# Dilated prompt attention run as a pipeline over its 24 tiles, with direct strided loads and stores and unnormalised results; the merge of heads fused with the turning of its rows

## What was changed

The copies by residue, the copies back, the scratch tensors of both and the separate turning stage are gone. The attention loads its rows directly with strided transfers, through rings of 4 slots for q and k and 6 for v, loads two masks once, and stores strided rows directly. A tile whose previous key block is wholly masked works on one block of 128 keys instead of two: 13 of the 24 tiles. The previous keys and their turned form are kept from the tile before and not loaded or turned again. Each engine runs over a skewed loop: TensorE turns the exponentials of tile t-2, turns q and k of tile t+1, scores tile t, and multiplies tile t-2 by v. A column of ones beside v gives the sum of the exponentials; the results are stored unnormalised, with that sum and the negated maximum in two extra columns, and no logarithm is taken there. The merge weights them, divides by the weighted sum, and goes on at once to turn each tile on TensorE and split it, with tanh of all gates taken at the start.

In the diff, removed lines of the attention and of the old merge are left out; they stand in the listing above.

```diff
+OW = HA * (DA + 2)
...
+def dilated_prompt(nc, tag, qk, z, mask, ident, out):
...
+    RQ, RV, RK, RS, RO, LAG = 4, 6, 3, 3, 4, 2
+    group = lambda f: f // PT
+
+    def has_prev(f):
+        g, n = f // PT, f % PT
+        return n > 0 if g == 0 else (n % 2 == 1 if g == 1 else False)
+
+    def rows(ap, f):
+
+        g, n = f // PT, f % PT
+        if g == 0:
+            return [(slice(0, P), ap[n * P:(n + 1) * P])]
+        v = ap.rearrange("(m r) c -> r m c", r=DIL[g][1])
+        if g == 1:
+            return [(slice(0, P), v[n // 2, n % 2 * P:(n % 2 + 1) * P])]
+        return [(slice(64 * a, 64 * a + 64), v[2 * n + a]) for a in range(2)]
+
+    parts = lambda f: 2 if group(f) == 2 else 1
+    blocks = lambda f: 2 if has_prev(f) else 1
...
+                for f in range(TF):
+                    g = group(f)
+                    col = lambda at: slice(at + g * AW, at + (g + 1) * AW)
+                    if f >= RQ:
+                        sp.wait_ge(qk_turned, f - RQ + 1)
+                    for a, at in enumerate((0, QA)):
+                        for p, r in rows(qk[0:SEQ, col(at)], f):
+                            sp.dma_start(qk_r[p, f % RQ, a], r).then_inc(qk_in[f % RQ], 16)
+                    if f == 0:
+                        sp.wait_ge(ones_set, 1)
+                    if f >= RV:
+                        sp.wait_ge(pv_done, f - RV + 2)
+                    for p, r in rows(z[0:SEQ, col(OFF_VA)], f):
+                        sp.dma_start(v_r[p, f % RV, :, 0:DA], r.rearrange("t (h d) -> t h d", d=DA)).then_inc(v_in[f % RV], 16)
...
+                for f in range(TF):
+                    pool.wait_ge(o_copied, f + 1)
+                    for p, r in rows(out[group(f)][0:SEQ], f):
+                        pool.dma_start(r, ot[p, f % RO].rearrange("p h d -> p (h d)")).then_inc(stored[f % RO], 16)
...
+                def turn_qk(f):
+                    pe.wait_ge(qk_in[f % RQ], used_slots(f, RQ, 2))
+                    if f:
+                        pe.wait_ge(qk_copied, f)
+                    for a in range(2):
+                        for pair in range(2):
+                            last = T(psT[:, 2 * a + pair], qk_r[:, f % RQ, a, pair * P:(pair + 1) * P], ident)
+                    last.then_inc(qk_turned, 1)
+
+                def score(f):
                     pe.wait_ge(qk_copied, f + 1)
+                    if f >= 2:
+                        pe.wait_ge(masked, f - 1)
+                    ends = {}
                     for pair in range(2):
...
+                        for blk in range(2 - blocks(f), 2):
+                            keys = kT[:, (f - 1 + blk) % RK, pair]
+                            for b in range(2):
+                                half = slice(DA * b, DA * b + DA)
+                                ends[b] = M(psS[:, f % 2, b, pair, blk * P:(blk + 1) * P], qT[half, f % 2, pair], keys[half], start=True, stop=True)
+                    for b in range(2):
+                        ends[b].then_inc(scored, 1)
+
+                def turn_p(f):
+                    pe.wait_ge(p_ready, f + 1)
+                    for n in range(blocks(f)):
+                        b = first_block[f] + n
+                        if b >= 2:
+                            wait_block(pe, b - 2)
+                        at = (2 - blocks(f) + n) * P
+                        for h in range(HA):
+                            last = T(psP[:, b % 2, h], s[:, f % RS, h, at:at + P], ident)
+                        last.then_inc(p_turned, 1)
+
+                def product(f):
+                    pe.wait_ge(v_in[f % RV], used_slots(f, RV, 1))
+                    if f:
+                        pe.wait_ge(o_copied, f)
+                    for n in range(blocks(f)):
+                        wait_block(pe, first_block[f] + n)
                     for h in range(HA):
...
+                        for n in range(blocks(f)):
+                            b = first_block[f] + n
+                            v = v_r[:, (f - blocks(f) + 1 + n) % RV, h]
+                            last = M(psO[:, h], pT[:, b % 3, h], v, start=(n == 0), stop=(n == blocks(f) - 1))
+                    last.then_inc(pv_done, 1)
+
+                pe.wait_ge(ones_set, 1)
+                turn_qk(0)
+                for t in range(TF + LAG):
+                    if t >= LAG:
+                        turn_p(t - LAG)
+                    if t + 1 < TF:
+                        turn_qk(t + 1)
+                    if t < TF:
+                        score(t)
+                    if t >= LAG:
+                        product(t - LAG)
+
...
+                def exps(f):
+                    lo = (2 - blocks(f)) * P
                     act.wait_ge(max_ready, f + 1)
                     for h in range(HA):
...
+                        x = s[:, f % RS, h, lo:2 * P]
+                        last = a.activation(x, x, ACT.Exp, scale=SC, bias=ot[:, f % RO, h, DA + 1:DA + 2])
+                    last.then_inc(p_ready, 1)
+
+                copy_qk(0)
+                for t in range(TF + LAG):
+                    f = t - LAG
+                    if f >= 0:
+                        for b in range(first_block[f], first_block[f + 1]):
+                            if b % 2 == 0:
+                                copy_block(act, lambda to, x: a.activation(to, x, ACT.Copy), b, f)
+                    if t + 1 < TF:
+                        copy_qk(t + 1)
+                    if 0 <= t - 1 < TF:
+                        exps(t - 1)
+                    if f >= 0:
+                        act.wait_ge(pv_done, f + 1)
+                        a.activation(ot[:, f % RO, :, 0:DA + 1], psO[:], ACT.Copy).then_inc(o_copied, 1)
...
+                def maxima(f):
+                    lo = (2 - blocks(f)) * P
+                    dve.wait_ge(scored, 2 * f + 2)
+                    if f >= RS:
+                        dve.wait_ge(p_turned, first_block[f - RS + 1])
+                    m = mk[:, 2] if group(f) == 2 else mk[:].rearrange("p a k -> p (a k)")[:, lo:2 * P]
                     for b in range(2):
...
+                        v.tensor_tensor(s[:, f % RS, b::2, lo:2 * P], psS[:, f % 2, b, :, lo:2 * P],
+                                               m.unsqueeze(1).to_broadcast([P, 2, 2 * P - lo]), ALU.add)
+                    v.drain().then_inc(masked, 1)
+                    v.reduce_max(mx[:], s[:, f % RS, :, lo:2 * P], AX.X)
+                    v.drain()
+                    if f >= RO:
+                        dve.wait_ge(stored[f % RO], used_slots(f - RO, RO, 1))
+                    v.tensor_scalar_mul(ot[:, f % RO, :, DA + 1], mx[:], -SC).then_inc(max_ready, 1)
+
+                dve.wait_ge(masks_in, 32)
+                for t in range(TF + LAG):
+                    f = t - LAG
+                    if f >= 0:
+                        for b in range(first_block[f], first_block[f + 1]):
+                            if b % 2:
+                                copy_block(dve, v.tensor_copy, b, f)
+                    if t < TF:
+                        maxima(t)
...
+def merge_heads(nc, tag, ol, h_b, z, g_row, ident, hi, lo):
...
+                def high(t):
+                    n = count(t)
+                    act.wait_ge(turned, t + 1)
+                    a.activation(hi[:, :, t * P:t * P + n], psT[:, t % 2, 0:KM, 0:n], ACT.Copy).then_inc(hi_done, 1)
+
+                for t in range(TILES):
+                    j, b, n = t % SLOTS, t % 2, count(t)
+                    wait_loaded(act, t)
+                    if t >= 2:
+                        act.wait_ge(mixed_done, t - 1)
+                    for h in range(HB):
+                        a.activation(junk[0:n, b, h], hb[0:n, j, h], ACT.Square, accum_out=ss[0:n, b, h:h + 1])
+                    a.drain()
+                    a.activation(sd[0:n, b], ss[0:n, b], ACT.Ln, scale=1.0 / DB, bias=eps[0:n])
+                    a.drain()
+                    a.activation(sd[0:n, b], sd[0:n, b], ACT.Exp, scale=-0.5, bias=half[0:n]).then_inc(sd_ready, 1)
+                    act.wait_ge(w_ready, t + 1)
+                    a.activation(w[0:n, b], w[0:n, b], ACT.Exp, scale=-1.0).then_inc(w_exp, 1)
+                    if t:
+                        high(t - 1)
+                high(TILES - 1)
...
+                def low(t):
+                    n = count(t)
+                    dve.wait_ge(hi_done, t + 1)
+                    c = slice(t * P, t * P + n)
+                    v.tensor_tensor(lo[:, :, c], psT[:, t % 2, 0:KM, 0:n], hi[:, :, c].bitcast(F32), ALU.subtract).then_inc(lo_done, 1)
+
+                for t in range(TILES):
+                    j, b, n = t % SLOTS, t % 2, count(t)
+                    wait_loaded(dve, t)
+                    nm = [ot[0:n, j, g, :, DA + 1] for g in range(GA)]
+                    v.tensor_tensor(mn[0:n], nm[0], nm[1], ALU.min)
+                    v.drain()
+                    v.tensor_tensor(mn[0:n], mn[0:n], nm[2], ALU.min)
+                    v.drain()
```

(184 more changed lines are left out.)

137 lines of the change are left out of this document (18 added, 119 removed).

## The computation

```python
DIL_CFG = ((128, 1), (512, 4), (2048, 16))
...
    s = ein('bgnqhd,bgnkhd->bgnhqk', qb, kk) * (dh ** -0.5)
...
    s = jnp.where(mask, s, -jnp.inf)
    m = jnp.max(s, axis=-1, keepdims=True)
    p = jnp.exp(s - m)
    l = jnp.sum(p, axis=-1, keepdims=True)
    o = ein('bgnhqk,bgnkhd->bgnhqd', p, vv) / l
    lse = (m + jnp.log(l))[..., 0]
...
def combine_groups(outs, lses):
    w = jax.nn.softmax(jnp.stack(lses, axis=0), axis=0)
    return jnp.sum(w[..., None] * jnp.stack(outs, axis=0), axis=0)
...
    hb = h_b * lax.rsqrt(jnp.mean(h_b * h_b, axis=-1, keepdims=True) + EPS)
    hb = (hb * g_mn.astype(F32).reshape(H_B, DH_B)).reshape(B, S, B_W) * jax.nn.sigmoid(og.astype(F32))
    cat = jnp.concatenate([o_a.reshape(B, S, H_A * DH_A), hb], axis=-1).astype(dtype)
    return cat @ w_out
```

## Baseline

| What | us |
|---|---|
| median of three runs | 5331.67 |
| the profiled execution's own time | 5327.34 |
| its span in the trace | 5325.6 |
| TensorE busy in the span | 3931.5 (74%) |
| VectorE busy | 1657.2 (31%) |
| ScalarE busy | 977.1 (18%) |
| GpSimd busy | 1442.9 (27%) |

### Its profile

One profiled execution on the slowest core, in us unless ns is written; L12 is line 12 of the kernel. 1 busy time (PEld: TensorE's weight loads), 2 busy tenths in 40 slices (PEclk: granted clock), 3 DMA queues, 4 the chain that ended last, 5 costly groups with the idle time before them and its releaser, 6 DMA issues. The chain is left out here.

```text
span 5325.6 us, 63783 instructions
## 1 busy us (share of the span) xinstructions
PE 3931.5 (74%) x23500; PEld 3473.1 (65%) x23500; DVE 1657.2 (31%) x3084; ACT 977.1 (18%) x2173; POOL 1442.9 (27%) x1031
## 2 busy tenths in 40 slices
PE   3999044544533899999692567799997558999998
PEld 3999033434522899999682557456654228999998
DVE  3000422223425322223203121346664232322322
ACT  1000023310112201001100011345543122100102
POOL 3332400000001533333523000134443015333333
PEclk7999555555655999999796676689999669999999
DMA  3221521151134111111287311310100321111111
GB/s 110 101 86 60 179 84 55 48 210 49 59 95 135 38 44 47 45 44 42 83 298 239 71 56 39 61 25 13 25 1 21 102 82 40 44 48 44 42 50 53
DMA packets 364821, 395.59 MB, mean 74 GB/s; under 512 B 82945, under 2 KB 330467, under 8 KB 361111
## 3 DMA queue, kind: packets, MB, share of 16 engines
q1 hardware_dynamic: 321274, 263.06, 16.3%
q10 hardware_dynamic: 32076, 82.57, 4.8%
q0 software_dynamic: 11248, 46.95, 2.5%
HBM read 326.48 MB, written 133.75 MB: 86 GB/s over the span
## 5 line engine op out<-in xcount | busy, mean ns | idle before, releaser
L550 PE MATMUL ffn_ps<-ffn_x_hi,ffn_w_hi 128*128 128x384 f32 (+1 forms) x2112 | 688.0, 326 | 17.2 <-DVE ffn_x_lo L223 17.2
L550 PE MATMUL ffn_ps<-ffn_x_lo,ffn_w_hi 128*128 128x384 f32 (+1 forms) x2112 | 684.6, 324 | 0.0
L550 PE MATMUL ffn_ps<-ffn_x_hi,ffn_w_lo 128*128 128x384 f32 (+1 forms) x2112 | 683.5, 324 | 0.0
L2266 POOL TENSOR_TENSOR nsa_p_p<-nsa_p_p,nsa_p_w 128x63 f32<-128x63 f32 (+8 forms) x384 | 299.4, 807 | 863.7 <-DVE nsa_p_w L2222 852.4
L395 POOL TENSOR_TENSOR ffn_w_hi<-ffn_w,ffn_zero 128x1024 fp32r<-128x1024 f32 (+2 forms) x152 | 254.0, 1671 | 911.6 <-PE ffn_ps L550 903.5
L550 PEld LDWEIGHTS ffn_ps<-ffn_x_hi,ffn_w_hi 128*128 128x128 f32 x2112 | 398.9, 189 | 19.6 <-issue 19.6
L550 PEld LDWEIGHTS ffn_ps<-ffn_x_hi,ffn_w_lo 128*128 128x128 f32 x2112 | 399.0, 189 | 0.0
L550 PEld LDWEIGHTS ffn_ps<-ffn_x_lo,ffn_w_hi 128*128 128x128 f32 x2112 | 398.9, 189 | 0.0
L550 PE MATMUL ffn_ps<-ffn_h_hi,ffn_w_hi 128*128 128x384 f32 (+1 forms) x1056 | 344.1, 326 | 16.8 <-DVEq L618 16.8
L550 PE MATMUL ffn_ps<-ffn_h_lo,ffn_w_hi 128*128 128x384 f32 (+1 forms) x1056 | 342.7, 324 | 0.0
L550 PE MATMUL ffn_ps<-ffn_h_hi,ffn_w_lo 128*128 128x384 f32 (+1 forms) x1056 | 342.6, 324 | 0.0
(11 more groups left out here) (520 smaller groups left out, 7407.1 us busy)
## 6 DMA issues: line engine op xcount, KB each, us to landing
out<-in_cache_a_kv ACTq DMA_DIRECT2D x8, 4088.0 KB
ffn_w<-in_w_ffn_gate SPq DMA_DIRECT2D x44, 512.0 KB, 3.9
ffn_w<-in_w_ffn_up SPq DMA_DIRECT2D x44, 512.0 KB, 3.9
z_ab<-ab_in_o SPq DMA_DIRECT2D x90, 218.0 KB, 2.0
ab_in_w<-in_w_in_ab POOLq DMA_DIRECT2D x10, 1744.0 KB, 8.3
dil_s_kv<-in_cache_a_kv SPq DMA_DIRECT2D x16, 1024.0 KB, 33.5
cmp_pg<-in_cache_c_cmp_kv SPq DMA_DIRECT2D x128, 128.0 KB, 2.0
nsa_s_kv<-in_cache_c_sel_kv SPq DMA_DIRECT2D x128, 128.0 KB, 2.1
```

Source lines behind the costliest of these rows:

```text
L550: last = nc.tensor.matmul(bank(q)[:, 0:n], x[:, slot, k], y[:, k, c:c + n], start=(k == 0 and m == 0), stop=(k == kc - 1 and m == 2))
L2266: g.tensor_tensor(row[:, at:at + c], row[:, at:at + c], w[:, m, br:br + 1].to_broadcast([P, c]), ALU.mult)
```

## A guess before measuring

The prediction took waits, not an engine, to bound the kernel where the change acts: 5332 - 284 (attention) - 52 (copies by residue) - 42 (copies back and merge) = 4954 us, between 4900 and 5035.

## Measured

Run time went down by 7.7%.

The changed kernel takes 4923.74 us (median of four runs, 4910.09 to 4942.36) against 5334.15 us for the kernel before, measured beside it: a ratio of 0.9234 with a 95% interval of 0.9193 to 0.9275, so 410 us less. The profiled execution took 4911.08 us, with a span of 4909.5 us. It is among the fastest of the four, so differences between the two traces add up to 416 us and not 410.

What follows compares the result with a forecast made beforehand.

Steps and rivals of the forecast that it cites:

- the stages are bound by waits, and lie on the only path: Attention, copies and merge: waits, not an engine, set the time; stages follow one another, so all gains count.
- TensorE's work falls to about 157 us at the clock of before, and half of that at full clock: Attention: 35 blocks instead of 48 cut TensorE's 215.47 us to about 157, or half of that at full clock.
- ScalarE, put at 88 us or less: Attention: without its 48 table loads and with fewer blocks, ScalarE's 148.90 us fall to 88 or less.
- some waits stay, 140 us for the attention: Attention: clock rises for part of the stage, some waits stay; 424.00 us become 140, 284 less.
- the copies by residue: Before the attention, 623.25 to 686.00 us: copies go, about 10 us of issuing the caches' rows stay; 52 us less.
- the copies back, the merge and the turning: Copies back to output projection, 131.6 us: fused merge, nine tiles of some 9 us plus 10, about 90; 42 less.
- The rival that would have made it slower: Attention: strided 256-byte and 1 KB pieces hold tiles to some 35 us, stage 840, program about 5650; chance of slower 0.02.

## Afterwards

### Why the prediction was right

**The outcome and its cause.** The kernel went from 5334.15 to 4923.74 us, 410 us, and the forecast was 378 us with the same mechanism. The main cause is that TensorE no longer waits in the attention: of the 424.0 us of that stage it stood idle 208.5, and in the 108.5 us of the new stage 18.4. On the chip, with the engines' order of before put back into the changed kernel, together with loads that start only when the tile two before has been copied out, and all else kept, the stage took 313.3 us instead of 108.5: 204.8 of the 315.5 us gained there hang on these two, 131.6 as idle time of TensorE (150.0 against 18.4) and 73.2 as longer matmuls (163.3 against 90.1 us busy) at a granted clock of 0.52. With the dropped key blocks and the logarithm put back and the pipeline kept, it took 160.9 us: they are worth 52.4 us. With all of that put back it took 366.6 us; of the 57.4 us that are still missing to 424.0, 47.2 are a longer wait for loads in the old stage, which loaded a mask and both key blocks for every tile. Which of these loads made it longer was not parted by a run; the mask landed only some 0.6 us after the keys and values.

**The step "the stages are bound by waits, and lie on the only path".** Right. The stages that were not changed kept their lengths (439.7 and 440.1 us for the two between attention and merge), so what the changed stages lost came off the end.

**The step "TensorE's work falls to about 157 us at the clock of before, and half of that at full clock".** Right. The scaling by blocks, 215.47 x 35/48, met 155.2 us at a granted clock of 0.53 in the run that had only the old order put back, and 90.1 us at 0.91 in the changed kernel. ScalarE, put at 88 us or less, took 70.0.

**The step "some waits stay, 140 us for the attention".** This is the term that was too large: it measured 108.5. The profiled execution passed the forecast gain of 378 us by 38, and 31.5 of them lie here. The 140 was not added up from parts; it lies between TensorE's 157 us at the clock of before and half of that. I had let TensorE pause between tiles and hold the higher clock only part of the time. It is idle 18.4 us in all, and from 650 us on, 8 us into the stage, the granted clock is 0.95, mostly the higher of its two levels, 2.4 GHz:

```profile
641.56:650.00 8.44, 6.30 (x36) 4.86 (x36) 2.78 (x6) 4.36 (x11) 0.00 (x0) 0.59 0.75 200
650.00:746.00 96.00, 83.83 (x760) 74.64 (x760) 58.77 (x108) 65.63 (x177) 17.18 (x32) 0.95 0.40 106
```

These are windows of the changed kernel; the column after the last count is the granted clock, 0.59 over the first tiles, ahead of which TensorE stood idle for 96.5 us, and 0.95 afterwards.

**What that term hid.** A wait of TensorE was paid twice. With the old order of the engines alone put back, the stage grew from 108.5 to 219.3 us, by 110.8 us, of which its idle time was 45.7 (64.1 less 18.4) and longer matmuls 65.0 (155.2 less 90.1), at a granted clock of 0.53, near the lower level of 1.2 GHz. When 13 matmuls of no use were added to every tile of that kernel to fill its pauses, the clock was 0.95 and the stage, at 168.4 us, 50.9 us shorter. The Trainium skill (TensorE: Matmul & The Clock Gate, "What's actually happening") puts it so: "the default state is throttled, and activity releases the throttle." The traces here agree: 0.53 with pauses in every tile (18.5 us in 24 waits for one copy alone), 0.95 with those pauses filled in part (39.3 us of idle time in place of 64.1).

**The copies.** For the copies by residue a gain of 52 us was foreseen, and 50.5 came. The forecast left ten microseconds for issuing the copies of the caches' rows, which are still made ahead of the attention, and counted to the attention's first load. To TensorE's first turn it is 17.4 us in the changed kernel; over this stretch the DMA engines are 94% busy, and the slowest load of q and k takes 9.7 us to land, against a median of 2.5. For the copies back, the merge and the turning 42 us were foreseen and 46.5 came. The fused merge has a period of 7.8 us a tile, and not 9. These gains are read from the two traces; no run put the copies or the old merge back.

**The rival that would have made it slower.** Strided loads and stores in pieces of 256 bytes and 1 KB were to hold a tile to 35 us. The tile views of the changed kernel give, for q and k first and v second, the time from issue to landing:

```profile
DMA to landing us min/median/max: 2.0/2.5/9.7
```

```profile
DMA to landing us min/median/max: 2.2/2.8/9.6
```

These are medians of 2.5 and 2.8 us, the stores have one of 2.3, and a tile takes 4.5 us on average (108.5/24); with several tiles loaded ahead, TensorE waited 1.2 us for loads within the stage.

### What to carry to other kernels

Where every engine is idle for about half of a stage or more, look first for the load that starts only when a tile ends and for the step that waits for the one just issued; a ring of loads and a skew of two tiles were worth 205 of 316 us here, dropping a quarter of the key blocks and the logarithm about 52. A wait that is put down to one load names the load that landed last, and not what dropping that load would gain: the mask named here landed some 0.6 us behind the load before it. Where TensorE pauses in every tile, as here, count a pause twice: the idle time, and the matmuls around it at the lower clock. When a term is sized from a trace at the low clock, work out both levels, and ask whether the change leaves TensorE pauses at all.

### What the runs showed of the hardware

Work that nobody reads made a stage faster: 312 added matmuls took 44.3 us of TensorE and shortened the attention stage, with the old order of the engines, from 219.3 us to 168.4, because the granted clock went from 0.53 to 0.95. They were turns of 32-bit data by the identity, so turns, too, brought the clock up here.

In the fused merge a minimum of two operands, each of four numbers a row, takes VectorE 1.10 us beside a GpSimd multiplication, and 0.15 us in the last tile, where GpSimd has no work. Timeline of the changed kernel, the last two tiles:

```profile
1258.19 0.17 DVE L1713 TENSOR_TENSOR merge_mn<-merge_ot 128x4 f32<-128x4 f32 x1
1258.25 1.26 POOL L1694 TENSOR_TENSOR merge_hh<-merge_hb,c_gain_b 32x512 f32<-32x512 f32 x1 [6.50 <-DVEq L1739]
1258.43 1.10 DVE L1715 TENSOR_TENSOR merge_mn<-merge_mn,merge_ot 128x4 f32<-128x4 f32 x1
...
1265.95 0.15 DVE L1713 TENSOR_TENSOR merge_mn<-merge_ot 32x4 f32<-32x4 f32 x1
1266.18 0.15 DVE L1715 TENSOR_TENSOR merge_mn<-merge_mn,merge_ot 32x4 f32<-32x4 f32 x1
```

The minimum ends as the multiplication ends (1259.53 and 1259.51 us). The Trainium skill (GPSIMD Engine Reference, Specifications) says that GpSimd's SBUF interfaces are shared with VectorE, with contention where VectorE's instruction has two SBUF inputs, as this one has; the trace agrees, with some 0.95 us in each of eight tiles. The last tile also has fewer rows (32 instead of 128), but the minimum just before it, of the same shape and begun ahead of the multiplication, takes 0.17 us with 128 rows and 0.15 with 32.
